# Packed constants, a separate event for K's rows, and a new event order in a hybrid attention and pooling layer

### What does this kernel compute?

```python
def reference(x, p, norm_pre, norm_post, w_in, b_f, w_pool, pool_scale, w_out, w_pg, w_pe):
    h = x                                         # (1, 1024, 1024), one layer
    hn = rms_norm(h, norm_pre[0])
    q, k, v, z_attn, f_logit, u_pool, z_pool = jnp.split(hn @ w_in[0], SPLIT_POINTS, axis=-1)
    log_f = jax.nn.log_sigmoid(f_logit + b_f[0])
    attn = forgetting_attention(q, k, v, log_f)   # 16 heads of 64; softmax(q.k/8 + c_t - c_s), causal, c = cumsum(log_f)
    attn = attn.reshape(B, S, 1024) * jax.nn.silu(z_attn)
    pool = multi_scale_pool(u_pool, w_pool[0], pool_scale[0]) * jax.nn.silu(z_pool)   # windows 2, 4, 8, 16
    mix = jnp.concatenate([attn, pool], axis=-1) @ w_out[0]
    h = h + rms_norm(mix, norm_post[0])
    gate = jax.nn.sigmoid(h @ w_pg[0])
    return h + gate * (p[0] @ w_pe[0])
```

### What was edited?

The constants come in three transfers where there were eight: the pre-norm gain rides with the first weight slot of v, the identity with the pool scale, the mask triangle with the forget bias, and ramp and halo together and later, with the masks. TensorE's warm-up has 16 matmuls where it had 10. The first quarter of v (`v0`) is cut into eight pieces of one k each where it had four of two. Moving a k unit out (`k1.0!`) now only frees its bank, and the high and low rows of K are written in a new event `kst1.0`. The list of all events is new: among much else, the second quarter of v comes before u, the first heads come between the units of u, and the first quarter of v takes up each k as it comes.

```diff
-PIECES = {"v": 8, "v0": 4, "k": 4, "q": 8, "z": 8, "zp": 8, "op": 8, "g": 8, "u": 4, "lin": 2, "pe": 2,
+PIECES = {"v": 8, "v0": 8, "k": 4, "q": 8, "z": 8, "zp": 8, "op": 8, "g": 8, "u": 4, "lin": 2, "pe": 2,
           "qt": 1, "zt": 1, "pt": 1, "ht": 1}
...
 TOK_BUFS = 4
-WARM_UP = 10
+WARM_UP = 16
...
 ORDER = """
-xload0.0 gload l0 s0 l10 l2 xsplit0.0 xsplit0.1 xload0.1 l3 s3 l1 s1 xsplit0.2 xsplit0.3 xsplit0.4 xload0.2 s2
...
-v0.1:0 v0.2:0 v0.3:0 tload0 tload1 s10 tload2 tload3 smalls k0.0:0 square1 l7 k0.0:1 k0.0:2 square2 xsplit1.0
-xsplit1.1 square3 rinv0 s7 v0.0:1 v0.1:1 v0.2:1 v0.3:1 v0.0:2 v0.1:2 xload1.1 l8 v0.2:2 v0.3:2 v0.0:3 v0.0! v0.1:3
...
-l15 s15 f_log q0.0:2 q0.0:3 q0.0:4 q0.0:5 q0.0:6 l19 s19 l18 s18 l17 s17 l16 s16 l20 s20 q0.0:7 l21 u0.0:0 u0.0:1
...
-s24 l23 u1.0:3 l27 unorm0 s23 s25 s27 slide0.0 l26 s26 u1.1:0 u1.1:1 pool0 u1.1:2 u1.1:3 q1.0:0 q1.0:1 q1.0:2 q1.0:3
...
-k1.0:0 s49 k1.0:1 k1.0:2 k1.0:3 k1.1:0 lin1.0:1 k1.1:1 lin1.0! scores0 z0.0:0 shift0 l48 cload0 s48 l47 s47 l51
-k1.1:2 exp0 k1.1:3 z0.0:1 z0.0:2 k1.0! s51 l50 s50 cload1 turn0 turned0 l52 s52 scores1 shift1 l54 s54 l53 s53
...
-turned1 l61 scores2 shift2 s56 l57 s57 v1.0:5 v1.0:6 v1.0:7 values1 z0.0! v1.0! collect1 v1.1:0 v1.1:1 v1.1:2 s61
-l58 exp2 cload2 v1.1:3 turn2 cload3 v1.1:4 scores3 shift3 exp3 s58 v1.1:5 v1.1:6 v1.1:7 v1.2:0 v1.2:1 v1.2:2 k2.0:0
...
-v1.2! s63 v1.3:2 v1.3:3 v1.3:4 l59 v1.3:5 turned3 v1.3:6 zs0 v1.3:7 l62 s62 l64 k2.1:0 k2.1:1 cload4 k2.1:2 l60 s59
...
-s93 k6.1! zp1.0:0 zp1.0:1 zp1.0:2 zp1.0:3 l98 l96 s98 s96 zt2.0:0 zt1.0! l97 s97 zt2.0! l99 zp1.0:4 zp1.0:5 scores12
-shift12 zp1.0:6 zp1.0:7 l102 s102 k7.0:0 k7.0:1 zp1.0! l101 l105 s99 s105 exp12 gated0.4 l100 s100 scores13 shift13
...
-op0.0:0 l111 s109 s111 l114 scores14 shift14 l116 s119 op0.0:1 s112 op0.0:2 op0.0:3 op0.0:4 op0.0:5 op0.0:6 op0.0:7
...
-oa1.0 oa1.1 l132 oa2.0 oa2.1 shift15 l129 late1 l130 s128 s122 s132 exp15 op1.0:4 op1.0:5 op1.0:6 zs3 values14 s124
...
+xsplit0.0 l0 v0.0:0 xload0.0 s0 l1 s1 xsplit0.1 xsplit0.2 xsplit0.3 l4 s4 xload0.1 xload0.2 xload0.3 l5 s5 l2
+xload0.4 xload0.5 l3 xload0.6 s2 v0.1:0 v0.2:0 v0.3:0 xsplit0.4 xsplit0.5 s3 xsplit0.6 xsplit0.7 square0 square1
+square2 xload0.7 smalls v0.0:1 v0.1:1 v0.2:1 tload0 tload1 tload2 v0.3:1 v0.0:2 tload3 v0.0:3 v0.1:2 v0.1:3 v0.2:2
...
+v0.6:7 v1.0:0 v1.0:1 v0.6! v0.7:6 l9 s9 v0.7:7 v0.7! k0.0! v1.0:2 q0.0:0 s14 spread1 l13 q0.0:1 l15 f_act s13 s15
+q0.0:2 halo v1.0:3 v1.0:4 v1.0:5 f_log l17 s17 masks v1.0:6 v1.0:7 v1.0! v1.1:0 v1.1:1 q0.0:3 q0.0:4 f_turn f_sum
+q0.0:5 v1.1:2 v1.1:3 l18 s18 v1.1:4 v1.1:5 v1.1:6 v1.1:7 v1.2:0 l16 s16 k0.1! cstore q0.0:6 q0.0:7 v1.2:1 l20 kst0.0
+kst0.1 k1.0:0 l21 q0.0! qt0.0:0 v1.1! qt0.0! v1.2:2 v1.2:3 v1.2:4 v1.2:5 v1.2:6 v1.2:7 v1.3:0 v1.3:1 l19 s19 v1.2!
+v1.3:2 v1.3:3 v1.3:4 cload0 scores0 v1.3:5 v1.3:6 v1.3:7 l25 shift0 exp0 s25 l24 s21 s20 l23 s23 l26 k1.0:1 k1.0:2
+k1.0:3 k1.0! kst1.0 u0.0:0 u0.0:1 turn0 turned0 s24 cload1 l22 s22 v1.3! u0.0:2 u0.0:3 k1.1:0 u0.0! k1.1:1 k1.1:2
+k1.1:3 k1.1! l27 s27 s26 values0 l28 s28 u0.1:0 u0.1:1 u0.1:2 u0.1:3 u0.1! collect0 unorm0 slide0.0 pool0 u1.0:0
+u1.0:1 u1.0:2 u1.0:3 scores1 l29 s29 l30 plsplit0 shift1 u1.0! l34 s34 u1.1:0 u1.1:1 u1.1:2 u1.1:3 u1.1! k2.0:0 l33
...
+scores2 slide1.1 turned1 u2.0:2 u2.0:3 u2.1:0 u2.1:1 cload2 pool1 shift2 l35 s35 plsplit1 u2.1:2 u2.1:3 exp2 u2.0!
...
+q1.0:4 s43 l44 s44 l42 s42 pool2 scores3 turn2 u3.0:0 u3.0:1 cload3 values1 collect1 q1.0:5 plsplit2 l45 q1.0:6
...
+scores12 kst6.1 l95 s95 l97 s97 shift12 l101 s101 l98 s98 l107 exp12 zp1.0:4 pt0.0! zp1.0:5 l100 collect11 s100 l99
+s99 zt2.0:0 zp1.0:6 zp1.0:7 l104 turn12 turned12 zp1.0! l102 s102 cload13 scores13 shift13 exp13 k7.0:0 k7.0:1
...
+scores14 shift14 late0 op0.0:1 op0.0:2 l114 s107 s111 l116 s108 l110 l121 s109 s117 op0.0:3 exp14 op0.0:4 l113
...
+oa0.0 scores15 shift15 s118 op1.0:1 s116 s119 l125 l120 zs3 oa0.1 l128 op1.0:2 op1.0:3 s121 exp15 s120 p_split l122
...
 
     kind, i, j = unit
     if kind == "v0":
-        return ("v0", i, piece)
+        return ("v0", i, piece // 2)
     if kind in ("v", "k"):
         return (kind, i, piece // 2)
     if kind == "u":
...
     xq = [[dram(f"xq{j}_{c}", [P, n, XCOLS]) for c, n in enumerate(X_CHUNKS[j])] for j in range(XPARTS)]
     x_tok = dram("x_tok", [TB, P, D])
     w = dram("w", [len(RING_SLOTS), P, SLOT])
-    w0 = dram("w0", [V0_SLOTS, P, 2 * WIDE])
+    w0_g = dram("w0_g", [P, KB + 2 * WIDE])
+    w0 = dram("w0", [V0_SLOTS - 1, P, 2 * WIDE])
     p_own = dram("p_own", [P, PB, P])
-    g_pre = dram("g_pre", [P, KB])
     g_post = dram("g_post", [1, D])
-    p_scale = dram("p_scale", [P, KB])
-    b_f = dram("b_f", [1, HEADS])
+    ident_scale = dram("ident_scale", [P, P + KB])
+    tri_b_f = dram("tri_b_f", [P, P + HEADS])
     valid = dram("valid", [1, S])
     hidden = dram("hidden", [1, S])
-    ramp = dram("ramp", [P, GROUPS, PAD])
-    halo = dram("halo", [P, PAD])
-    ident_in = dram("ident_in", [P, P])
-    tri_in = dram("tri_in", [P, P])
...
-        tri_f, o = at("tri_f", [P, P], F32, o)
-        bf_sb, o = at("bf_sb", [P, HEADS], F32, o)
+        w0_in_raw, w0_in_low, o = pair_at("w0", [P, KB + V0_SLOTS * 2 * WIDE], o)
+        gpre, first_in = w0_in_raw[:, 0:KB], w0_in_raw[:, 0:KB + 2 * WIDE]
+        w0_raw, w0_l = [t[:, KB:KB + V0_SLOTS * 2 * WIDE].rearrange("p (n c) -> p n c", n=V0_SLOTS) for t in (w0_in_raw, w0_in_low)]
+        tri_bf, o = at("tri_bf", [P, P + HEADS], F32, o)
...
         G_COLS = [slice(0, HALF), slice(HALF, HALF + GC), slice(HALF + GC, D)]
-        SMALLS = 6
+        SMALLS = 2
 
         block = ctx.enter_context(nc.Block())
...
 
                 if SLOT_KEYS[m][0] == "v0":
                     n = SLOT_KEYS[m][2]
-                    sp.dma_start(w0_raw[:, n], w0[n]).then_inc(w0_in[n], 16)
+                    if n == 0:
+                        sp.dma_start(first_in, w0_g).then_inc(w0_in[n], 16)
+                    else:
+                        sp.dma_start(w0_raw[:, n], w0[n - 1]).then_inc(w0_in[n], 16)
                     return
                 if BEFORE[m] == "x":
                     done(sp, LAST_X)
...
                     if b >= TOK_BUFS:
                         sp.wait_ge(squared, b - TOK_BUFS + 1)
                     sp.dma_start(tok[:, b % TOK_BUFS], x_tok[b]).then_inc(tok_in[b % TOK_BUFS], 16)
-                elif e[0] == "gload":
-                    sp.dma_start(gpre[:], g_pre).then_inc(g_in, 16)
                 elif e[0] == "smalls":
-                    sp.dma_start(bf_sb[:], b_f.broadcast_to([P, HEADS])).then_inc(small_in, 16)
-                    sp.dma_start(ramp_sb[:], ramp).then_inc(small_in, 16)
-                    sp.dma_start(halo_sb[:], halo).then_inc(small_in, 16)
-                    sp.dma_start(pscale[:], p_scale).then_inc(small_in, 16)
-                    sp.dma_start(ident[:], ident_in).then_inc(small_in, 16)
-                    sp.dma_start(tri_f[:], tri_in).then_inc(small_in, 16)
+                    sp.dma_start(tri_bf[:], tri_b_f).then_inc(small_in, 16)
+                    sp.dma_start(ident_pscale[:], ident_scale).then_inc(small_in, 16)
                 elif e[0] == "masks":
                     sp.wait_ge(spread_done, XPARTS)
+                    sp.dma_start(ramp_halo_sb[:], ramp_halo).then_inc(ramp_in, 16)
                     sp.dma_start(valid_sb[:], valid.broadcast_to([HEADS, S])).then_inc(f_in, 16)
                     sp.dma_start(hidden_sb[:], hidden.broadcast_to([HEADS, S])).then_inc(f_in, 16)
                 elif e[0] == "cstore":
...
                 if kind == "v0":
 
                     b_h, b_l = weights(m, WIDE)
-                    for kk in range(2):
-                        k = 2 * n + kk
-                        x_split(KB * (j // 4) + k + 1)
-                        last = three(dst[:, 0:WIDE], x_h[:, k, j * P:(j + 1) * P], x_l[:, k, j * P:(j + 1) * P],
-                                     b_h[:, kk], b_l[:, kk], k == 0, k == KB - 1)
+                    x_split(KB * (j // 4) + n + 1)
+                    last = three(dst[:, 0:WIDE], x_h[:, n, j * P:(j + 1) * P], x_l[:, n, j * P:(j + 1) * P],
+                                 b_h[:, n % 2], b_l[:, n % 2], n == 0, final)
                 elif kind == "v":
 
                     kp, sub = divmod(n, 2)
...
                     n = e[1]
                     pair, hd = divmod(n, 2)
                     if n == 0:
+                        pe.wait_ge(consts, 3)
                         for b in SCORE_BANKS:
                             pe.wait_ge(pj_free[b], EARLY[b])
                     else:
...
                 ps = bank_at(bank(unit))
                 free = pj_free[bank(unit)]
                 blocks = ps.rearrange("p (b t) -> p b t", t=P)
-                if kind not in ("op",):
+                if kind not in ("op", "k"):
                     done(act, unit)
                 if kind == "v0":
                     act.wait_ge(rinv_done, j // 4 + 1)
...
```

(108 more changed lines are left out.)

44 lines of the change are left out of this document (10 added, 34 removed).

### What did one profiled run look like?

One profiled execution on the slowest core, in us unless ns is written; L12 is line 12 of the kernel. 1 busy time (PEld: TensorE's weight loads), 2 busy tenths in 40 slices (PEclk: granted clock), 3 DMA queues, 4 the chain that ended last, 5 costly groups with the idle time before them and its releaser, 6 DMA issues.

```text
span 361.8 us, 5419 instructions; the slowest of 8 cores (355.7 to 361.8 us)
## 1 busy us (share of the span) xinstructions
PE 336.7 (93%) x2028; PEld 296.3 (82%) x2028; DVE 245.6 (68%) x449; ACT 211.1 (58%) x395; POOL 0.2 (0%) x4
## 2 busy tenths in 40 slices
PE   5899997887998999999999999999999997997795
PEld 5899986766777999888898988899998786876585
DVE  1647488989996834466861356792666878989795
ACT  3676897467875633345742235462634747858873
POOL 0000000000000000000000000000000000000000
PEclk9699999999999999999999999999999998998989
DMA  7989677887389200734530163631331947999951
GB/s 172 305 302 318 215 157 203 226 244 235 92 152 262 77 2 0 183 95 147 188 89 0 24 180 95 183 132 60 93 111 29 265 107 210 303 241 301 296 182 59
DMA packets 29578, 59.13 MB, mean 163 GB/s; under 512 B 3904, under 2 KB 4544, under 8 KB 29552
## 3 DMA queue, kind: packets, MB, share of 16 engines
q1 hardware_dynamic: 29552, 58.79, 57.4%
HBM read 58.19 MB, written 0.59 MB: 162 GB/s over the span
## 4 chain that ended last, share of the span: by engine, by line
PE 58%; DMA 8%; DVE 6%; ACT 2%; issue 1%; SPq 0%; ACTq 0%
PE pj L621 15%; PE pj L622 15%; PE pj L623 15%; DMA w_raw<-w 6%; PE tp L632 4%; PE pv L815 3%; DMA x_own<-x_tok 2%; PE sc L791 2%; PE sc L790 2%; DVE w_l L1068 1%; ACT e_sb L941 1%; ACT w_h L822 1%; PE sc L621 1%; DVE e_sb L1157 1%; PE pj L632 0%
## 5 line engine op out<-in xcount | busy, mean ns | idle before, releaser
L1068 DVE TENSOR_TENSOR w_l<-w_raw,w_h 128x512 fp32r<-128x512 f32 (+1 forms) x152 | 99.7, 687 | 40.2 <-ACT w_h L822 39.4
L822 ACT ACTIVATE w_h<-w_raw 128x512 fp32r<-128x512 f32 (+1 forms) x152 | 89.4, 625 | 47.9 <-DMA w_raw<-w 47.1
L621 PE MATMUL pj<-w_h,x_hl 128*128 128x256 f32 (+2 forms) x264 | 81.2, 308 | 5.5 <-DVE x_hl L1077 4.1
L623 PE MATMUL pj<-w_h,x_hl 128*128 128x256 f32 (+2 forms) x264 | 79.1, 300 | 0.0
L622 PE MATMUL pj<-w_l,x_hl 128*128 128x256 f32 (+2 forms) x264 | 79.1, 299 | 0.0
L621 PEld LDWEIGHTS pj<-w_h,x_hl 128*128 128x128 f32 x264 | 51.1, 194 | 8.0 <-DVE w_l L1068 5.4
L622 PEld LDWEIGHTS pj<-w_l,x_hl 128*128 128x128 f32 x264 | 51.1, 194 | 1.3 <-issue 0.2
L623 PEld LDWEIGHTS pj<-w_h,x_hl 128*128 128x128 f32 x264 | 51.0, 193 | 1.3
L621 PE MATMUL pj<-x_hl,w_h 128*128 128x512 f32 x120 | 47.9, 399 | 0.0
L622 PE MATMUL pj<-x_hl,w_h 128*128 128x512 f32 x120 | 46.8, 390 | 0.0
L623 PE MATMUL pj<-x_hl,w_l 128*128 128x512 f32 x120 | 46.8, 390 | 0.0
(11 more groups left out here) (203 smaller groups left out, 538.5 us busy)
## 6 DMA issues: line engine op xcount, KB each, us to landing
w_raw<-w SPq DMA_DIRECT2D x148, 256.0 KB, 4.6
cb<-c_scratch SPq DMA_DIRECT2D x16, 512.0 KB, 4.8
tok<-x_tok SPq DMA_DIRECT2D x8, 512.0 KB, 13.3
x_raw<-xq SPq DMA_DIRECT2D x8, 256.0 KB, 8.0
x_raw<-xq SPq DMA_DIRECT2D x4, 512.0 KB, 10.8
w_raw<-w SPq DMA_DIRECT2D x4, 272.0 KB, 7.4
gpost_b<-g_post SPq DMA_DIRECT2D x1, 512.0 KB, 10.4
x_own<-x_tok SPq DMA_DIRECT2D x1, 512.0 KB, 7.7
```

The source lines that it names most:

```text
L621: pe.matmul(dst, a_h, b_h, start=start, stop=False)
L623: return pe.matmul(dst, a_l, b_h, start=False, stop=stop)
L822: return act.activation(dst, src, ACT.Copy, scale=scale)
L1068: dve.tensor_tensor(slot_at(w_l, m), slot_at(w_raw, m), f32(slot_at(w_h, m)), ALU.subtract).then_inc(w_lo, 1)
```

### How long did it take before?

| | |
|---|---|
| time, median of 3 runs | 364.13 us (363.98 to 366.12) |
| profiled execution: its own time | 363.6 us |
| its span, slowest core (core 1) | 361.8 us |
| spans of the eight cores | 355.7 to 361.8 us |
| TensorE busy | 336.7 us (93%) |
| VectorE busy | 245.6 us (68%) |
| ScalarE busy | 211.1 us (58%) |
| HBM traffic over the span | 58.19 MB read, 162 GB/s |

### What was predicted before the run?

TensorE sets the time, so only its idle or slow stretches can be won: 2.5 us head, 5 plus 0.5 middle, 0 end and packed constants, 8 in all, from 364.1 to 356 us (350 to 362.5 eight times in ten).

### Faster or slower?

Change in run time: -2.5%.

The changed kernel takes 355.51 us (354.23 to 357.01, four runs) against 364.79 (363.98 to 366.12) for the kernel before on the same chip: the ratio is 0.9753, with a 95% interval of 0.9716 to 0.9789, or 9.3 us less. The spans of the eight cores in the profiled executions fall from 358.9 to 350.1 us in the mean. In some executions the cores of a die show a lower clock and a longer time; ratios leave these out, and where a kernel has no others, its undisturbed cores are compared.

What follows compares the result with a forecast made beforehand.

Steps and rivals of the forecast that it cites:

- What bounds the kernel: Whole kernel: TensorE sets the time; where it is full nothing is won, only where it is idle or slow.
- The head: First 18 us: longer warm-up removes the rest before real work and keeps the clock up; 2.5 us won.
- To about 8.5 us: Head: sixteen warm-up matmuls last 1.6 times 4.64, 7.4 us, so they end at about 8.5 us.
- The packed constants: Constant transfers: packing saves a few issues and small packets while TensorE is busy; 0 us won.
- The middle: 45 to 120 us: moved v, k and first heads fill TensorE's gaps; 5 of 7.5 us, then 0.5 of 1.4.
- v's second quarter ahead of u fills the gaps: 45 to 90 us: v's moved matmuls, many per split weight, should fill TensorE's gaps; part of the 5 us.
- inside the 5: K's rows in an event of their own let VectorE free a bank earlier; counted within the middle's 5 us.
- The end: Heads 12 to 15, output projection and gate nearly keep their places; gaps of 2.95 and 1.75 us stay, 0 won.
- the two gaps that the forecast named: TensorE gaps of 2.95 us at 320 to 330 and 1.75 us at 340 to 350, forecast to stay.
- The other side: 45 to 90 us: early heads load VectorE, gaps grow from 7.5 to 13, 369 us; slower by over 1%: 0.08.

### Why was the prediction right, and which of its steps were not?

The main cause of the measured 9.3 us is the new order of events behind the first 150, with K's rows stored in an event of their own placed to suit it. With the whole head put back (warm-up, packed constants and the order of the first 150 events) the kernel still took 0.980 of the time before, 5.6 us less, and TensorE's idle time and lost clock from 45 to 120 us were 1.2 us where the kernel before has 7.8. The interval of that ratio, 0.972 to 0.988, leaves the order behind the head between half of the gain and all of it. The head gives the rest, 3.6 us in the mean spans of the cores (354.6 us without it, 351.0 with it). The two are not independent: without the head, the stretch from 45 to 270 us also lost 4.3 us instead of 2.2.

**What bounds the kernel.** The prediction said that TensorE sets the time and that only its idle stretches and those at a lower clock can be won. That held: its busy time hardly moved (336.7 to 333.1 us on the slowest cores), and idle time plus lost clock fell from 28.7 to 19.1 us in the mean of the cores.

**The sum.** It was 2.5 us for the head, 5.5 for the middle and 0 for the end, 8 in all. The traces have 4.0, 5.6 and 0, and the time 9.3. The total is near, and the terms are near as well but for the head; the mechanisms behind them are less so.

**The head.** It put 2.5 us on the clock: six more warm-up matmuls were to last to about 8.5 us and leave no rest before real work. This is the term that was mis-sized. The head's stretch gave 4.0 us, 1.8 of clock and 2.2 of idle time; that real work would come sooner was said, but priced at nothing. On the slowest core the warm-up ended at 6.5 us. The rest before the first real matmul fell from 3.07 to 0.74 us mainly as that matmul came 1.6 us sooner (7.24 against 8.82), and 2.66 us of rest came behind it. The Trainium skill, "TensorE: Matmul & The Clock Gate", section "What's actually happening", says that throttling is the default and activity releases it; the trace agrees, for the first 20 instructions of the warm-up take 4.64 us and twelve more (two for each matmul) only 0.74 us longer, 5.38 in all. "To about 8.5 us" was wrong for that reason: it multiplied a mean over the first twenty, of which the early ones take longest.

That the longer warm-up helps the clock was right, but in the time it is worth nothing alone. A matmul of 128x272 takes 0.29 us at a granted clock of 1.00, and in parts of the head 0.43. In the kernel before all eight cores have matmuls at that pace in the first 18 us, in the changed kernel two, with 10 warm-up matmuls put back five, with 16 but the old order of the head six, and with the whole head undone all eight. So it takes the long warm-up and the earlier, denser real work. Yet with 10 warm-up matmuls the ratio was 0.9749, no worse than 0.9753.

**The packed constants.** They were put at 0, as a few small transfers while TensorE is busy. The 0 held: with the constants in transfers of their own again the ratio was 0.9765 (0.9712 to 0.9817), and the mean span 350.6 us against 351.0. The reason held only in part. In that kernel x and the gain come ahead of the first weight slot while TensorE has nothing to do, and its first real matmul started at 7.90 us instead of 7.24; idle time and lost clock rose by 1.1 us in the first 45 us and were made up later.

**The middle.** It took 5 of the 7.5 us idle from 45 to 90 us on one core, and 0.5 behind. In the mean of the cores all of it went, 6.8 us with the clock, and 0.3 from 90 to 120; 1.5 us came back from 120 to 270, where nothing was forecast. That is 5.6 net against 5.5. So close a match is partly luck: taking 5 of 7.5 left room for what returns, but no return was named.

Its mechanism was half of the matter. "v's second quarter ahead of u fills the gaps" is true of those gaps: moved alone in the kernel before, it cut them to 0.8 us on a core, and opened 8.8 us from 90 to 180, so that the undisturbed cores took 363.4 us in the mean instead of 359.4. The matmuls that fill one gap had filled another. What the prediction did not price is the rest of the order. In the kernel with v moved alone TensorE waited 2.3 us for a head's `exp` and 3.0 for split weights between 90 and 180 us on one core; in the changed kernel that stretch has 2.2 us of idle time in all, with VectorE as busy (68.3 us against 69.0 on that core). v's early place is needed there too, though not by a clean measure: with v put back late in the new order the kernel took 1.071 of the time before.

**K's rows in their own event, "inside the 5".** This failed as a gain by itself. Put alone into the order of before, up to ten events late, it made the kernel slower, 1.024 of the time before; with v moved as well 1.032. But in the new order, writing the rows at once again cost 4.3 points (1.019 against 0.975), and ScalarE's wait for VectorE's product of K rose from 7.9 to 39.7 us. The event is a freedom that only a fitting order pays for. The Trainium skill, same page, section "Architectural detail: the array is 16× 32×32, not 1× 128×128", has ScalarE and VectorE strictly first in, first out; the 39.7 us are what early events at the head of such a queue wait, with everything behind them.

**The end.** It was forecast to stay, and it did. From 270 us on, idle time and lost clock are 13.3 us in both kernels, and on the slowest cores the two gaps that the forecast named are 2.91 and 1.93 us where they were 2.95 and 1.75.

**The other side.** Early heads were to overload VectorE and open the gap at 45 to 90 us to 13, for 369 us. In the new order VectorE was less busy there (29.1 of 45 us where it was 39.2), and a core ran 315 matmuls there where it ran 239; v's matmuls need few splits. A gap of that size, 12.0 us, did appear in the kernel with v put back late.

What stays open: how the middle's gain divides between the early heads and the fine order of loads, splits and pieces. No run moved the heads alone, and the patched kernels carry the cost of a rough patch as well as that of the part they test.

### What carries over to other kernels?

Where one engine is full in one stretch and starved in another, moving dense work ahead only moves the gap unless something takes its place; look at both windows before and after, and expect part of the gain back behind (here 1.5 us of 7.1). When the kernel gets shorter, the same window holds later work: compare whole stages, not slices. An in-order engine should meet an event about when its input is ready: the same store cost 4.3 points at once and 2.4 elsewhere when late. Test a reordering as a whole and by what remains when everything else is undone, as parts cut out of it measure the cut too. And a saving in one stretch of a trace is not yet a saving in time: the 1.1 us of idle time and lost clock that the packed constants save in the first 45 us showed in no span.

### What did the runs show of the hardware?

Three of the kernels (K's event alone in the order of before, the same with v moved, and the changed kernel with the old head order) ran on a chip where the kernel before took 369.5 us instead of 364 to 365, and TensorE, full from 18 to 45 us, was granted a clock of 0.81 to 0.89 there. So times from different chips are not to be compared, only ratios to the kernel before on the same one. The page of the changed kernel with the old head order shows the stretch (each digit a fortieth of the span, in tenths of full speed):

```profile
PEclk9888899999999999999999999999999997998989
```

The first ten microseconds differ between cores of one execution: the 16 warm-up matmuls took 5.38 us on one core and 6.47 on another.

The granted clock of the record can be too high in the first 18 us. On two cores of the kernel before it is 1.00 from 9 to 18 us, as on cores at full speed, while 14 and 24 of their first 24 matmuls of 128x272 took 0.41 us or more, against 0.29 at full speed. The duration of one known matmul is the check.
